# A hybrid block of gated recurrence and dilated attention: un-normed products of the first two chunks, and an attention read-out by heads

## The edit

The chunks 0 and 1 are multiplied for the first pair of recurrence heads without the root: the columns are only scaled by `norm_w` (`raw_high` on ScalarE, `raw_low` on VectorE). The forget logits are multiplied by the root afterwards (`scale_forgets`, VectorE, with the spread root kept in `rb`), the inputs when they are read out of PSUM. For chunk 0 the sums of squares are taken from the columns, by ScalarE and a small matmul, and its token rows are no longer loaded. Columns and weights of the first group come in alternating quarters; the small constants move from the SyncE queue to ScalarE's. Later the columns of chunks 0 and 1 are loaded a second time (`columns_again`) and normed (X 4 and X 5), for all later products. The diagonals move from VectorE to ScalarE, all low parts of columns and those of the first two weight groups from GpSimd to VectorE; token rows have two sets of buffers.

In the attention a group is now one head with both query tiles. The values of a head lie as high and low halves beside each other, 128 columns; the high and the low probabilities are multiplied with both, two matmuls of 256 columns per key tile instead of three, and the two halves of the output are added by VectorE. The last batch of a group has three narrow pairs of 128 columns. The scores and two batches of transposes stand earlier in the list, the read-outs two by two.

```diff
 def all_steps():
...
+    s = [("CD",), ("X0",), ("WD", 1), ("XC", 1), ("XT", 1), ("XC", 2), ("XT", 2), ("XC", 3), ("XT", 3), ("F", 0, 0, 0), ("F", 0, 1, 0)]
+    s += [("W", 1), ("LB",), ("SS",), ("I", 0, 0, 0), ("XD", 0), ("RAW", 1, 0), ("RB", 0), ("FS", 0, 0), ("RAW", 1, 1), ("FE", 0, 0, 0)]
+    s += [("I", 0, 0, 1), ("IE", 0, 0), ("RX", 0), ("XA", 1)]
+    s += [("F", 0, 0, 1), ("T", 0, 0, 0), ("FS", 1, 0), ("FE", 0, 1, 0), ("I", 0, 1, 0), ("XD", 1), ("XA", 2), ("RB", 1), ("T", 0, 1, 0), ("FS", 0, 1), ("FE", 0, 0, 1)]
+    s += [("F", 0, 1, 1), ("XD", 2), ("XM", 2), ("S", 0, 0), ("X", 2, 0), ("T", 0, 0, 1), ("FS", 1, 1), ("X", 2, 1), ("FE", 0, 1, 1), ("I", 0, 1, 1), ("IE", 0, 1), ("RX", 1)]
+    s += [("F", 0, 0, 2), ("T", 0, 1, 1), ("FE", 0, 0, 2), ("XA", 3), ("F", 0, 1, 2), ("S", 0, 1), ("T", 0, 0, 2), ("FE", 0, 1, 2)]
+    s += input_steps(0, 2, [("XD", 3), ("XM", 3), ("X", 3, 0), ("XD", 4), ("XD", 5), ("X", 3, 1)]) + [("T", 0, 1, 2)]
+    s += block_steps(0)
...
-        s += ([("SC", a + 1)] if more else []) + [("PT", g, 2), ("PV", g, 0), ("PT", g, 3)] + ([("AO", g - 1)] if g else [])
-        s += [("PV", g, 1)] + ([("EX", a + 1)] if more else []) + [("PT", g, 4), ("W", 16 + g // 4, g % 4), ("PV", g, 2)]
...
+        s += ([("SC", a + 1)] if more else []) + [("PT", g, 2)] + ([("N", a)] if more else []) + [("PT", g, 3), ("PV", g, 0), ("PV", g, 1), ("PT", g, 4)]
+        s += ([("EX", a + 1)] if more else []) + ([("NS", a - 4), ("NS", a - 3)] if g else []) + ([("SC", a + 2)] if soon else []) + ([("AO", g - 1)] if g else [])
+        s += [("PV", g, 2), ("PV", g, 3)] + ([("N", a + 1), ("PT", g + 1, 0), ("PT", g + 1, 1)] if more else [])
...
         def unit(u):
-            return u // 4, (u // 2) % 2, 2 * (u // 4) + u % 2
+            return u // 4, u % 2, u // 2
...
+        def batch(b):
+            if b < BATCHES - 1:
+                return [(2 * i + qt, qt, 2 * b + i) for i in range(2) for qt in range(Q_TILES)]
+            return [(0, 1, 8), (1, 1, 9), (2, 0, NEAR_TILE)]
...
+            def first_columns():
+                for i in range(PIECES):
+                    ks_ = slice(PIECE * i, PIECE * i + PIECE)
+                    sp.dma_start(*x_piece(0, i)).then_inc(raw_landed[i], 16)
+                    sp.dma_start(w_raw[0][:, ks_, :], w_all[0, i].rearrange("p (k c) -> p k c", k=PIECE)).then_inc(w_landed[0][i], 16)
...
-                    vh, vl = (v[r_, pair // 2, t, cols] for v in (v_hi, v_lo))
-                    ph, pl = (x[n % 3][r_, i].rearrange("p a b -> p (a b)") for x in (pT_hi, pT_lo))
...
-                    nc.tensor.matmul(dst, vh, ph, start=first, stop=False)
-                    nc.tensor.matmul(dst, vh, pl, start=False, stop=False)
-                    last = nc.tensor.matmul(dst, vl, ph, start=False, stop=end)
+                parts = pT_hi[n % 3], pT_lo[n % 3]
+                if b < BATCHES - 1:
+                    for i in range(2):
+                        for part in parts:
+                            last = nc.tensor.matmul(acc_bank(g)[:, 0:HALF], values_of(g, 2 * b + i), part[:, i].rearrange("p a b -> p (a b)"),
+                                                    start=b == 0 and i == 0 and part is parts[0], stop=False, skip_group_check=True)
...
+            def raw_high(c, k):
+                nc.scalar.activation(xh[:, :, c, k, :], x_raw[:, :, c, k, :], ACT.Copy, scale=nw[:, k:k + 1]).then_inc(S["raw_hi"], 1)
...
+            def first_columns():
+                act.wait_ge(S["nw_landed"], 16)
+                for i in range(PIECES):
+                    w_high(0, i)
+                    act.wait_ge(raw_landed[i], 16)
+                    for k in range(PIECE * i, PIECE * i + PIECE):
+                        raw_high(0, k)
+                        nc.scalar.activation(squares_[:, k, :].rearrange("p (s a) -> p s a", s=2), x_raw[:, :, 0, k, :], ACT.Square).then_inc(S["squared"], 1)
...
+            def raw_low(c, k):
+                dve.wait_ge(S["raw_hi"], KT * c + k + 1)
+                stt(xl[:, :, c, k, :], x_raw[:, :, c, k, :], nw[:, k:k + 1], xh[:, :, c, k, :].bitcast(F32), ALU.mult, ALU.subtract).then_inc(S["raw_lo"], 1)
...
+            def scale_forgets(z, j):
...
+                tt(kp[:, :], bank[z], rb[:, j, :]).then_inc(S["f_scaled"], 1)
...
             def attended(g):
...
+                tick(tt(gate_, sums, gate_))
                 settle()
+                tick(tt(high_part[rows, :], acc_bank(g)[0:HD, 0:HALF], gate_))
+                tick(tt(low_part[rows, :], acc_bank(g)[HD:P, 0:HALF], gate_))
+                settle()
+                tt(gate_, high_part[rows, :], low_part[rows, :], ALU.add).then_inc(S["ao_done"], 1)
```

More of the change, by code:

```diff
@@ L65, in block_steps @@
+    s += [("W", g + 2), ("W", g + 3)] + ([("X", 5, 1)] if p == 0 else []) + [("WD", g + 4), ("Q", p), ("W", g + 4), ("WD", g + 5), ("L", p, 0), ("Z", p)]
     return s
 def all_steps():
[L70 to L79, removed]
@@ L128 @@
 FREE_AFTER.update({18: ("SC", 7), 19: ("SC", 15)})
+NORMS = (0, 1, 2, 3, 0, 1)
+RAW = 2
+SCALED = [s for s in STEPS if s[0] == "FS"]
 F_PAST = [s for s in STEPS if s[0] == "F" and s[3] < PAST]
@@ L227, in build @@
         xtok = [r0.take(f"xtok{t}", [D]) for t in range(4)]
-        xsq, diag = r0.take("xsq", [D]), r0.take("diag", [4, P])
+        xsq = r0.take("xsq", [D])
+        xtok_odd = [at(f"xtok_odd{t}", BH_AT + D * t, [D]) for t in range(4)]
+        squares_ = at("squares", L_AT, [KT, CHUNK])
+        diag_a, diag_b = at("diag_a", KTB_AT, [4, P]), at("diag_b", STAGED_AT, [4, P])
+        rb = staged.rearrange("p (c a) -> p c a", c=RAW)
         r2 = Room(PHASE, LIMIT)
@@ L234, in build @@
         after_angles = Room(OHG_AT, r2.at)
-        pr1, mask1, pr0 = (after_angles.take(name, [WIDTH[i]]) for name, i in (("pr1", 0), ("mask1", 1), ("pr0", 0)))
+        pr1, mask1, pr0 = (after_angles.take(name, [WIDTH[i]]) for name, i in (("pr1", 1), ("mask1", 1), ("pr0", 0)))
         ta, tb, tc, td = (r2.take(n, [512]) for n in ("ta", "tb", "tc", "td"))
@@ L263, in build @@
         i_placed, z_placed = sem("i_placed"), sem("z_placed")
-        tok_landed = [sem(f"tok_landed{t}") for t in range(4)]
+        tok_landed = [[sem(f"tok_landed{z}_{t}") for t in range(4)] for z in range(2)]
+        raw_landed = [sem(f"raw_landed{i}") for i in range(PIECES)]
         xT_landed = [[sem(f"xT_landed{c}_{half}") for half in range(2)] for c in range(PAST + 1)]
@@ L382, in slot, with x_low_done, use_of, diag_of @@
             return n % 2 if n < 18 else n - 16
-        def x_low_done(c, k):
-            return S["xl_odd_done" if k % 2 else "xl_even_done"], KT // 2 * c + k // 2 + 1
+        def x_low_done(n, k):
+            return S["xl_done"], KT * (n - RAW) + k + 1
+        def use_of(p, c):
+            return c + 4 if p and c < RAW else c
+        def diag_of(n):
+            return diag_b if n == 5 else diag_a
+        def norm_bank(n):
+            return bank[7] if n < RAW or n == 5 else bank[6]
+        def raw_squares(i):
+            return squares_[:, PIECE * i:PIECE * i + PIECE, :]
+        def tok_buffer(c, t):
+            return (xtok, xtok_odd)[c % 2][t]
         def walk(handlers):
@@ L538, in w_wait, with row_norms, sum_of_squares, x_wait @@
                 if n is not None and k % PIECE == 0:
[L539 to L544, removed]
+                    pe.wait_ge(*((S["w_first"], PIECES * n + k // PIECE + 1) if n < 2 else (S["w_ready"], PIECES * (n - 2) + k // PIECE + 1)))
+            def row_norms(n):
+                pe.wait_ge(S["diag_done"], 4 * (n + 1))
+                if n == 1:
+                    pe.wait_ge(S["rb_kept"], 1)
+                elif n == 5:
+                    pe.wait_ge(S["rb_kept"], 2)
+                elif n > RAW:
+                    pe.wait_ge(S["u_done"], KT * (n - RAW))
                 for t in range(4):
-                    last = nc.tensor.matmul(bank[6][:, t * P:t * P + P], ones[:, :], diag[:, t, :], start=True, stop=True)
+                    last = nc.tensor.matmul(norm_bank(n)[:, t * P:t * P + P], ones[:, :], diag_of(n)[:, t, :], start=True, stop=True)
                 last.then_inc(S["rb_mm"], 1)
+            def sum_of_squares():
+                pe.wait_ge(S["ss_added"], 1)
+                for t in range(4):
+                    last = nc.tensor.matmul(bank[7][:, t:t + 1], squares_[:, 0, t * P:t * P + P], ones[:, 0:1], start=True, stop=True)
+                last.then_inc(S["ss_mm"], 1)
+            def x_wait(p, c, k):
+                if p == 0 and c < RAW:
+                    pe.wait_ge(S["raw_lo"], KT * c + k + 1)
+                else:
+                    pe.wait_ge(*x_low_done(use_of(p, c), k))
             def forgets(p, z, j):
@@ L554, in forgets @@
                     return
-                if j > 0:
+                if p == 0 and 0 < j <= RAW:
+                    pe.wait_ge(S["f_scaled"], SCALED.index(("FS", z, j - 1)) + 1)
+                elif j > 0:
```

(143 more changed lines are left out.)

133 lines of the change are left out of this document (60 added, 73 removed).

## The computation

```python
u = rms_norm(h, norm_w[layer])
proj = jnp.einsum('bsd,dc->bsc', u, w_in[layer])       # S 2048, D 1024, 4096 columns
hg_q, hg_f, hg_i, hg_z, at_q, at_k, at_v, at_z = jnp.split(proj, split_points, axis=-1)
o_hg = hgrn2_mixer(q, f_logit, i, lb)                  # f = lb + (1-lb) sigmoid(f_logit); S_t = diag(f_t) S_{t-1} + (1-f_t) outer i_t
o_hg = rms_norm_per_head(o_hg) * g * silu(hg_z)
q, k = rope(at_q), rope(at_k)                          # 8 heads of 64
for window, dilation in ((128, 1), (512, 4), (2048, 16)):
    outs, lses += dilated_window_attention(q, k, v, window, dilation)
o_at = sum(softmax(lses) * outs) * silu(at_z)
h = h + concatenate([o_hg, o_at]) @ w_out
return rms_norm(h, final_norm_w)
```

## The kernel as it stood

| | |
|---|---|
| median of 3 runs | 539.13 us |
| the profiled execution's own time | 538.31 us |
| its span (slowest core) | 536.5 us |
| spans of the 8 cores | 528.3 to 536.5 us |
| TensorE matmul (PE) busy | 501.2 us, 93% |
| weight load (PEld) | 470.5 us, 88% |
| VectorE (DVE) | 284.8 us, 53% |
| ScalarE (ACT) | 197.7 us, 37% |
| GpSimd (POOL) | 152.0 us, 28% |
| mean granted TensorE clock | 0.983 |
| DMA | 58.31 MB, mean 109 GB/s |

### Profiler output for the unedited kernel

How to read it: one execution, slowest core, us unless ns; L and a number is a source line. 1 busy time by engine, 2 the same in 40 slices (tenths; PEclk the granted TensorE clock), 3 DMA queues, 4 the chain that set the end, 5 groups by cost and what they waited for, 6 DMA issues and landing times.

```text
span 536.5 us, 8805 instructions; the slowest of 8 cores (528.3 to 536.5 us)
## 1 busy us (share of the span) xinstructions
PE 501.2 (93%) x3596; PEld 470.5 (88%) x3596; DVE 284.8 (53%) x593; ACT 197.7 (37%) x366; POOL 152.0 (28%) x146
## 2 busy tenths in 40 slices
PE   0399899999999999999999999999999989999995
PEld 0289798989999988989999998998999988889895
DVE  0758685821794594410494730395442266787614
ACT  4374646342511221222422120041323267676542
POOL 0663131335710000103703030070341202323381
PEclk9999999999998998999998989999999999999999
DMA  8979191034500000004810140467377991200312
GB/s 230 301 258 272 44 272 42 1 70 122 163 21 2 1 1 1 1 2 106 223 45 1 38 119 1 145 235 194 117 220 192 239 263 44 80 0 1 136 62 78
DMA packets 26807, 58.31 MB, mean 109 GB/s; under 512 B 3216, under 2 KB 4880, under 8 KB 26512
## 3 DMA queue, kind: packets, MB, share of 16 engines
q1 hardware_dynamic: 26768, 57.76, 37.4%
HBM read 47.52 MB, written 6.55 MB: 101 GB/s over the span
## 4 chain that ended last, share of the span: by engine, by line
PE 88%; DVE 4%; DMA 3%; ACT 3%; issue 1%; POOL 1%; SPq 0%; POOLq 0%; ACTq 0%; DVEq 0%
PE bank L513 12%; PE bank L514 12%; PE bank L515 12%; PE bank L567 5%; PE bank L569 5%; PE bank L568 5%; PE bank L528 4%; PE bank L529 4%; PE bank L527 4%; PE bank L758 3%; PE bank L778 3%; PE bank L654 3%; DMA xtok<-in_x_tok 2%; PE bank L796 2%; PE bank L609 2%; PE bank L798 1%
## 5 line engine op out<-in xcount | busy, mean ns | idle before, releaser
L1012 POOL TENSOR_TENSOR w_lo<-w_raw,w_hi 128x512 fp32r<-128x512 f32 x80 | 104.4, 1327 | 158.4 <-ACT w_hi L839 141.1
L513 PE MATMUL bank<-w_hi,xh 128*128 128x256 f32 x224 | 64.7, 289 | 0.0
L514 PE MATMUL bank<-w_lo,xh 128*128 128x256 f32 x224 | 64.1, 286 | 0.0
L515 PE MATMUL bank<-w_hi,xl 128*128 128x256 f32 x224 | 64.1, 286 | 0.0
L839 ACT CAST w_hi<-w_raw 128x512 fp32r<-128x512 f32 x80 | 47.2, 620 | 41.5 <-DMA w_raw<-in_w_all 40.9
L513 PEld LDWEIGHTS bank<-w_hi,xh 128*128 128x128 f32 x224 | 43.7, 195 | 0.2 <-issue 0.2
L515 PEld LDWEIGHTS bank<-w_hi,xl 128*128 128x128 f32 x224 | 43.7, 195 | 0.0
L514 PEld LDWEIGHTS bank<-w_lo,xh 128*128 128x128 f32 x224 | 43.7, 195 | 0.0
L567 PE MATMUL bank<-xh,w_hi 128*128 128x512 f32 x96 | 39.8, 415 | 2.9 <-POOL xl L1012 2.9
L568 PE MATMUL bank<-xl,w_hi 128*128 128x512 f32 x96 | 38.9, 405 | 0.0
L569 PE MATMUL bank<-xh,w_lo 128*128 128x512 f32 x96 | 38.9, 405 | 0.0
(11 more groups left out here) (219 smaller groups left out, 1431.2 us busy)
## 6 DMA issues: line engine op xcount, KB each, us to landing
w_raw<-in_w_all SPq DMA_DIRECT2D x80, 256.0 KB, 4.4
xtok<-in_x_tok SPq DMA_DIRECT2D x16, 512.0 KB, 9.6
x_raw<-in_x_cols SPq DMA_DIRECT2D x12, 512.0 KB, 12.0
ks<-keys SPq DMA_DIRECT2D x16, 336.0 KB, 11.1
keys<-turned SPq DMA_DIRECT2D x8, 512.0 KB, 4.1
b_raw<-in_x_cols SPq DMA_DIRECT2D x4, 512.0 KB, 12.0
qd<-turned SPq DMA_DIRECT2D x16, 128.0 KB, 2.7
tab<-in_rope SPq DMA_DIRECT2D x1, 1344.0 KB, 7.4
```

Source lines behind the costliest of these rows:

```text
L513: nc.tensor.matmul(dst, a_hi, b_hi, start=(k == 0), stop=False)
L514: nc.tensor.matmul(dst, a_hi, b_lo, start=False, stop=False)
L515: last = nc.tensor.matmul(dst, a_lo, b_hi, start=False, stop=(k == KT - 1))
L1012: return nc.gpsimd.tensor_tensor(dst, a, b, op)
```

## Expected

The prediction took TensorE to bound the kernel, busy 501.2 of 536.5 us. From 539 us it took off 12 net for the start and 6 for the attention: 521 us, range 512 to 530.

## On the chip

New time over old: 0.9851, so faster.

Four runs had a median of 534.83 us (530.65 to 551.49); in two of them (538.84 and 551.49) some cores were granted a lower clock, and the comparison goes by the other two, 530.65 and 530.82 us. The ratio to the kernel before is 0.9851, 95% interval 0.9827 to 0.9875: about 8 us were gained, where 18 were forecast.

A forecast was written before the change was run, and what follows sets the result against it.

The forecast's parts named there:

- That the first products come early: Start: un-normed first product near 8 us instead of 24.66, first 48 products done near 20 instead of 36; 16 us gross.
- the arrival: Start: the first quarters of columns and weights, 768 KB, land at about 5.8 us, at the rate of the token rows.
- What VectorE's new work gives back: First 110 us: over 30 us of added VectorE passes cause 4 to 6 us of new TensorE waits; net gain 12.
- the sum: Whole kernel: 539 us less 12 for the start and 6 for the attention gives 521 us.
- The attention: Attention loop: fewer products, about 2.4 us a head against 3.36 a group, 1 us for each of eight groups; net 6.
- a reserve for VectorE: Attention loop: VectorE, busy 8.33 of 10 us, leaves 8 us a group near its limit; net gain taken as 6 us.
- The fear that VectorE would pace the loop: Attention loop: VectorE, busy 8.33 of 10 us, could set the pace and eat the gain; part of the 543 us case.
- The strongest way to slower: VectorE's extra 30 us delay TensorE's early products and VectorE paces the attention: about 543 us; chance of slower 0.03.

## Review

### Why the prediction was right or wrong

**The main cause of the outcome.** The gain is the attention's: with fewer products it takes 71.0 instead of 80.3 us, and put alone into the old kernel it gave 528.5 us against 538.6. The new start gives nothing: alone it made the kernel 3.1 us slower (541.6 us). Its head start of 13 us on TensorE is gone by the recurrence's level products, because VectorE's levels, 20.4 us of passes behind the query gate that make the operands of those products, come only 1.4 us earlier than before, and TensorE then waits 2.44 us and runs at half clock for 10. With the last half of the second norming of chunk 1 left out, which stood in front of that gate, the kernel took 523.05 instead of 530.7 us.

**That the first products come early: the mechanism right, the size a little off.** The forecast was a first product near 8 us, 48 products done near 20 where the kernel before has them near 36, and 16 us of gross gain. Measured on the slowest core: 11.46 us, 25.1 us against 38.5, and 13.4. The size that failed is the arrival: the first quarters were to land at 5.8 us, and ScalarE began on the weights at 8.77; the second quarter of the weights landed at 12.8. ScalarE's 20 passes, forecast as 12.6 us, took 12.5, from 8.77 to 21.26 us.

**What VectorE's new work gives back: the step that failed.** The forecast was 4 to 6 us of new TensorE waits out of VectorE's new passes, so that 12 us stay; about 15 were given back: all 13.4, and 1.9 more by the first score. The forecast counted VectorE's passes as a load on 110 us and not as an order. On the slowest core the lead went in three steps. Until 83 us it fell from 13.4 to 7.7: TensorE waited 1.2 us for diagonals, and at 73 us 2.04 us for keys whose forget passes stood behind 16 norm passes of chunk 2 in VectorE's list, then ran at a granted clock of 0.51 and 0.64 in the 4 us from 76. This part is read from the trace, and no run took it out. Until 119 us it fell to 4.9, mostly by 16 norm products of the second round (about 1.8 us). At the level products (M) the remaining lead was lost and more. There the forecast had missed that the kernel before was balanced already: TensorE came at 158.14 us to levels that were ready at 157.94, and on another core it waited 0.8 us. Earlier products are worth nothing there unless the levels are earlier too. In the new kernel the query products were done 4.9 us earlier, but the query gate only 1.8, since ScalarE and VectorE first did the last half of the second norming, which itself had waited on ScalarE for weights still landing (1.88 and 1.52 us). Without that half the levels were ready at 153.6 instead of 156.6 us, the wait was gone, and the state update that follows came 7.4 us earlier. With no second norming at all the kernel took 521.7 us, against 528.5 with the new attention and the old start: of the head start of 13 us about 7 stay then, at the price of columns that are not normed.

**The clock: not in the sum.** From the first level product to the state update TensorE took 27.2 us instead of 23.9 on the slowest core: after the wait it had a granted clock of 0.50, the lower level of 1.2 GHz, for 158 to 168 us. Half clock can follow these narrow products without such a wait as well, but for less time. Worked out from the mean granted clock between the two points (1 less the clock, times the stretch, divided by 0.5), it lasted 10.3 to 13.8 us on the 8 cores of the new kernel, each with 2.4 us of wait; on the 8 cores of the kernel before, with at most 1.0 us of wait, it was 0 to 6.7 us, and in the one without the late half, with at most 0.2, it was 0 to 6.6. In the mean over the cores the stretch took 27.8 us, against 23.8 in either of those two, so the wait of 2.4 us cost about 6. The Trainium skill (TensorE: Matmul & The Clock Gate, Part 1: The HAM clock gate) says that "the default state is throttled, and activity releases the throttle"; the trace agrees in that 0.50 comes behind the wait and 1.00 stands ahead of it. It differs in that TensorE, at work on these narrow products, was busy 4.00 of 4.00 us from 158 to 162 and again from 162 to 166 us, and the clock stayed at 0.50.

**The attention: right, and too small.** Forecast were 6 us, 1 us for each of eight groups less a reserve for VectorE; it was 9.3, or 1.16 us a group. With a third product put back, which is eight products of 256 columns and three narrow ones of 128 more for a head, the attention took 80.2 us again, so it was the products. At 0.118 us for a wide one that puts a narrow one at about 0.07 ((9.2 / 8 - 8 x 0.118) / 3), where the forecast's 2.4 us for a head had taken 0.085. By these prices a head's products take 1.05 us less than a group's did, which is about 8.4 of the 9.3 us; the rest is left for the new order and its shorter waits, and was not measured apart. The fear that VectorE would pace the loop did not come true: it was busy 9.6 of 10 us, and TensorE still 10.0.

**The strongest way to slower** that the forecast named was VectorE's new work in front of TensorE's products together with an attention loop paced by VectorE, 543 us. Its first half happened, its second did not; the new start with the old attention, at 541.6 us against 538.6, shows what the first half is worth.

### What to carry to other kernels

A head start on the bottleneck engine lasts only to the next point where it meets another engine's chain: look in the profile of before for the place where the other engine is ready just when it comes (here 157.94 and 158.14 us), and ask what moves that chain. In a list of steps that every engine walks in order, a deferred piece of work has to stand where its engine is idle, not ahead of the gate of a long chain: here 5 us of passes in front of the query gate cost 7.6 us (leaving them out was measured, moving them was not tried). And a short wait may cost more than its length, when a stretch of half clock follows it: here 2.4 us cost about 6.

### What the runs showed of the hardware

Part of the level chain is long while GpSimd runs beside it. In the kernel after, GpSimd makes low parts of weights from 135.43 us on, 8 passes in 10.92 us; VectorE's copies and products of 256 columns then take about the time of one GpSimd pass each, and a third or less without it. VectorE's timeline, the same lines of the code for the first head, beside GpSimd, and for the second, with no GpSimd pass under way:

```profile
138.48 1.40 DVE L1199 TENSOR_TENSOR Ab<-fb 128x256 f32<-128x256 f32 x1
139.81 1.38 DVE L1352 COPY Ab<-fb 128x256 f32<-128x256 f32 x1
141.12 1.36 DVE L1353 COPY Rb<-fb 128x128 f32<-128x128 f32 x1
...
169.18 0.43 DVE L1199 TENSOR_TENSOR Ab<-fb 128x256 f32<-128x256 f32 x1
169.52 0.29 DVE L1352 COPY Ab<-fb 128x256 f32<-128x256 f32 x1
169.73 0.27 DVE L1353 COPY Rb<-fb 128x128 f32<-128x128 f32 x1
```

The Trainium skill (SBUF — State Buffer, Who interferes with whom) says that copies in VectorE's two-port modes, and VectorE instructions with two SBUF inputs beside a GpSimd instruction that reads SBUF, contend with GpSimd, and that the one that issues second is blocked for the whole instruction of the other. The trace agrees: the copy took 1.38 us beside GpSimd, 0.29 us without it. The three passes took as long in the kernel before (1.41, 1.38 and 1.38 us), so they are no part of what the change did; that moving GpSimd's work away would shorten the chain was not tried.
